# Gate and up weights in units of 4 row blocks by 512 columns, chunks in groups of four

## What was changed

Chunks of a gate and an up in turns become groups of four gate chunks and four up chunks, with a group of two and two at the end. A unit is 4 row blocks by 512 columns and serves half of the contraction of four chunks, so a group needs two units at once; unit 10 (the last 256 columns) keeps 8 row blocks by 256 columns. The first product on VectorE, (tanh + 1) times the gate, stands at the gate chunk and no longer at the up chunk, and `scr` has four places. Early units of the last tile are now those of 12 gate and 8 up chunks, ten units as before.

```diff
--- before.py
+++ after.py
@@ -32,7 +32,6 @@
 NCAST = 2
 NMIX = 14
 NPT = 6
-NEX = 10
 NDIR = 34
 LATE = [17, 19, 21, 22, 23, 25, 26, 28, 29, 31]
 SS1, R1, SS2, R2, SS3, R3, SSA, SL0, RL, SCA = (0, 4, 8, 12, 16, 20, 24, 28, 32, 36)
@@ -217,7 +216,11 @@
 
     def chunk(j, s):
 
-        return ("gu"[s % 2], s // 2) if s < 2 * NF else ("d", (s - 2 * NF) // 11, (s - 2 * NF) % 11)
+        if s < 40:
+            return "gu"[s % 8 // 4], 4 * (s // 8) + s % 4
+        return ("gu"[(s - 40) // 2], 20 + s % 2) if s < 2 * NF else ("d", (s - 2 * NF) // 11, (s - 2 * NF) % 11)
+
+    gu_units = lambda f: (f // 4 * 2, f // 4 * 2 + 1) if f < 20 else (10,)
 
 
 
@@ -238,6 +241,7 @@
         mn[mlast] += 1
 
     xload_at, early = {}, {}
+    is_early = lambda j, kind, f: j == J - 1 and f < (12 if kind == "g" else 8)
     for p in range(J + 2):
         for s in range(NSLOTS):
             now += 1
@@ -249,10 +253,13 @@
                 j, ck = p - 1, chunk(p - 1, s)
                 if ck[0] in "gu":
                     take_f((ck[0], j, ck[1]), s % 4)
-                    if ck[1] % 2 == 0 and j == J - 1 and ck[1] < NEX:
-                        early[ck[0], ck[1] // 2] = len(early)
-                    elif ck[1] % 2 == 0:
-                        f_loads.append([(j, ck[0], ck[1] // 2), (ck[0], j, ck[1] + 1), now + 2])
+                    if ck[1] % 4 == 0:
+                        last = min(ck[1] + 3, NF - 1)
+                        for i in gu_units(ck[1]):
+                            if is_early(j, *ck):
+                                early[ck[0], i] = len(early)
+                            else:
+                                f_loads.append([(j, ck[0], i), (ck[0], j, last), now + last - ck[1]])
                 else:
                     if ck[2] == 0:
                         for b in range(tiles[j]["nb"]):
@@ -296,7 +303,9 @@
     keeps = [i for i in range(NDIR) if i not in LATE] + [NDIR + u for u in LATE]
     order += [(f_loads[i][2] - 5, 1, i, ("keep", i)) for i in keeps]
     direct_at = {(0, (29, 30, 36, 39, 40, 41, 42, 43, 44, 45)[i]): i for i in range(2 * NFW)}
-    direct_at |= {divmod(f_loads[i - NFW][2] - 1, NSLOTS): i for i in direct[2 * NFW:]}
+    direct_at = {at: [i] for at, i in direct_at.items()}
+    for i in direct[2 * NFW:]:
+        direct_at.setdefault(divmod(f_loads[i - NFW][2] - 1, NSLOTS), []).append(i)
 
     def turns(of, i):
 
@@ -338,7 +347,7 @@
         biasT = sb("biasT", [128, 8, 256], BF16)
         biasS = sb("biasS", [128, 8, 16], BF16)
         biasN = sb("biasN", [64, 8, 64], BF16)
-        scr = sb("scr", [128, 2, 512])
+        scr = sb("scr", [128, 4, 512])
         gfin = sb("gfin", [128, D])
         gw = sb("gw", [128, 2, 4, 128], BF16)
         ident = sb("ident", [128, 128], BF16)
@@ -392,7 +401,10 @@
             if kind == "dn":
                 return w_d_r[:, 4 * i[1]:min(4 * i[1] + 4, NF), i[0] * 512:(i[0] + 1) * 512]
             if kind in "gu":
-                return w_gu_r[kind][:, :, i[0] * 256:(i[0] + 1) * 256]
+                if i[0] == 10:
+                    return w_gu_r[kind][:, :, 2560:2816]
+                q, kh = divmod(i[0], 2)
+                return w_gu_r[kind][:, 4 * kh:4 * kh + 4, 512 * q:512 * q + 512]
             if kind == "in":
                 return w_in_r[:, :, i[0] * 256:(i[0] + 1) * 256]
             if kind == "out":
@@ -655,19 +667,22 @@
                             pe.wait_ge(a_factor, 4)
                         for b in range(nb):
                             wait_taken(pe, ("t2", j, b))
-                    if j == J - 1 and f < NEX:
-                        n = early[ck[0], f // 2]
-                        pe.wait_ge(early_sem(n), early_count(n))
-                        place = early_place(n)
-                    else:
-                        if f % 2 == 0:
-                            f_loaded(j, ck[0], f // 2)
-                        place = fplace(fslot[j, ck[0], f // 2])
-                    wv = place.rearrange("p (k a c) -> p a k c", k=8, a=2)
+                    us = gu_units(f)
+                    places = []
+                    for n in us:
+                        if is_early(j, *ck):
+                            pe.wait_ge(early_sem(early[ck[0], n]), early_count(early[ck[0], n]))
+                            places.append(early_place(early[ck[0], n]))
+                        else:
+                            if f % 4 == 0:
+                                f_loaded(j, ck[0], n)
+                            places.append(fplace(fslot[j, ck[0], n]))
+                    kn = 8 // len(us)
+                    wv = [w.rearrange("p (k a c) -> p a k c", k=kn, a=16 // kn) for w in places]
                     t = f_free((ck[0], j, f))
                     for k in range(8):
-                        i = pe.matmul(psF[t][:, TS], lhsT=wv[:, f % 2, k, :], rhs=ffnT[:, k, TS], start=(k == 0),
-                                      stop=(k == 7))
+                        i = pe.matmul(psF[t][:, TS], lhsT=wv[k // kn][:, f % 4, k % kn, :], rhs=ffnT[:, k, TS],
+                                      start=(k == 0), stop=(k == 7))
                     i.then_inc(f_filled[t], 1)
                 else:
                     _, half, c = ck
@@ -871,9 +886,11 @@
                 if ck[0] == "g":
                     f = ck[1]
                     wait_ffilled(a, ("g", j, f))
-                    if NF * j + f >= 2:
-                        wait_ftaken(a, ("u", j, f - 2) if f >= 2 else ("u", j - 1, NF + f - 2))
-                    a.activation(out=scr[:, f % 2, TS], in_=psF[fbank(("g", j, f))][:, TS], func=AF.Tanh,
+                    if f >= 4:
+                        wait_ftaken(a, ("u", j, f - 4))
+                    elif j:
+                        wait_ftaken(a, ("u", j - 1, (20, 21, 18, 19)[f]))
+                    a.activation(out=scr[:, f % 4, TS], in_=psF[fbank(("g", j, f))][:, TS], func=AF.Tanh,
                                  scale=0.5).then_inc(a_tanh, 1)
 
             def square3(j, b):
@@ -1087,12 +1104,15 @@
             def feed_forward(j, s):
                 T, ck, TS = tiles[j], chunk(j, s), slice(0, tiles[j]["ntok"])
                 nb, nr = T["nb"], T["nr"]
-                if ck[0] == "u":
+                if ck[0] == "g":
                     f = ck[1]
-                    tg, tu, s0 = fbank(("g", j, f)), fbank(("u", j, f)), scr[:, f % 2, TS]
+                    tg, s0 = fbank(("g", j, f)), scr[:, f % 4, TS]
                     v.wait_ge(a_tanh, NF * j + f + 1)
                     v.scalar_tensor_tensor(out=s0, in0=s0, scalar=1.0, in1=psF[tg][:, TS], op0=ALU.add,
                                            op1=ALU.mult).then_inc(f_taken[tg], 1)
+                elif ck[0] == "u":
+                    f = ck[1]
+                    tu, s0 = fbank(("u", j, f)), scr[:, f % 4, TS]
                     wait_ftaken(v, ("g", j, f))
                     wait_ffilled(v, ("u", j, f))
                     if j == 0 and f % 4 == 2 and f // 4 < NFW and f // 4 in keeps:
@@ -1478,8 +1498,8 @@
                         g.tensor_copy(out=biasS[:], in_=biasT[:, :, 128:144]).then_inc(g_bias, 1)
                     if (p, s) in mixing_at:
                         cast_mixing(g, mixing_at[p, s])
-                    if (p, s) in direct_at:
-                        cast_direct(direct_at[p, s])
+                    for i in direct_at.get((p, s), []):
+                        cast_direct(i)
                     if p == J - 1 and s in early_at:
                         load_early(early_at[s])
                     if (p, s) in cast_at:
```

## The computation

```python
x = x + mix
xn = rms_norm(x, norm_ffn)
x = x + (jax.nn.silu(xn @ w_gate) * (xn @ w_up)) @ w_down   # 1024 -> 2816 -> 1024
```

## The kernel as it stood

| what | value |
|---|---|
| time, median of 2 runs | 3446.44 us (3379.72 and 3513.17) |
| profiled execution: its time | 3220.48 us |
| profiled execution: span of the slowest core | 3218.9 us (all cores: 3201.4 to 3218.9) |
| TensorE (PE) busy | 3032.5 us, 94% |
| VectorE (DVE) busy | 1717.0 us, 53% |
| ScalarE (ACT) busy | 1468.4 us, 46% |
| GpSimd (POOL) busy | 877.1 us, 27% |
| DMA, mean | 177 GB/s, 569.47 MB |

### Profiler output for the unedited kernel

One profiled execution on the slowest core, in us unless ns is written; L12 is line 12 of the kernel. 1 busy time (PEld: TensorE's weight loads), 2 busy tenths in 40 slices (PEclk: granted clock), 3 DMA queues, 4 the chain that ended last, 5 costly groups with the idle time before them and its releaser, 6 DMA issues.

```text
span 3218.9 us, 59121 instructions; the slowest of 8 cores (3201.4 to 3218.9 us)
## 1 busy us (share of the span) xinstructions
PE 3032.5 (94%) x18054; PEld 1500.8 (47%) x18054; DVE 1717.0 (53%) x2670; ACT 1468.4 (46%) x2675; POOL 877.1 (27%) x1487
## 2 busy tenths in 40 slices
PE   5498999999999999999999999999999999999985
PEld 2244444454444445444444545444444544445443
DVE  4454564555655465555646555654656555455432
ACT  4345263553627254362625446273534627354241
POOL 5223242322313122241312223141222213132141
PEclk9899999999999999999999999999999999999997
DMA  9998978646555553755555374564647465563976
GB/s 166 166 200 161 208 175 216 204 137 205 156 174 170 163 184 113 224 172 167 170 174 180 122 220 135 184 186 157 191 140 214 131 192 177 159 183 102 275 225 197
DMA packets 203534, 569.47 MB, mean 177 GB/s; under 512 B 21528, under 2 KB 67680, under 8 KB 203232
## 3 DMA queue, kind: packets, MB, share of 16 engines
q1 hardware_dynamic: 122048, 426.36, 45.0%
q0 software_dynamic: 79872, 138.52, 17.9%
q10 hardware_dynamic: 1312, 0.81, 0.1%
HBM read 529.90 MB, written 68.24 MB: 186 GB/s over the span
## 4 chain that ended last, share of the span: by engine, by line
PE 86%; DMA 5%; issue 3%; ACT 2%; DVE 2%; POOL 1%; SPq 1%; ACTq 0%; DVEq 0%; POOLq 0%
PE psF L669 36%; PE psF L685 18%; PE psM L703 13%; PE psM L823 7%; PE psM L715 4%; PE psM L752 3%; DMA fw<-wsc 3%; PE psO L783 2%; PE psM L644 2%; PE psM L724 1%; DMA fw<-w_up 1%; DMA mw<-w_out 1%; DVE X L1239 1%; PE psM L807 1%; ACT pT L995 0%
## 5 line engine op out<-in xcount | busy, mean ns | idle before, releaser
L669 PE MATMUL psF<-ffnT,fw 128*128 128x512 bf16 (+1 forms) x5744 | 1289.7, 374 | 25.1 <-DMA fw<-wsc 17.5
L669 PEld LDWEIGHTS psF<-ffnT,fw 128*128 128x128 bf16 x5744 | 544.6, 98 | 636.1 <-issue 36.4
L685 PE MATMUL psF<-fw,hT 128*128 128x512 bf16 (+1 forms) x2860 | 656.4, 380 | 5.0 <-DMA fw<-wsc 3.9
L703 PE MATMUL psM<-actT,mw 128*128 128x512 bf16 (+1 forms) x2176 | 492.7, 370 | 13.2 <-DMA mw<-w_in 7.0
L685 PEld LDWEIGHTS psF<-fw,hT 128*128 128x128 bf16 (+1 forms) x2860 | 275.0, 98 | 309.0 <-issue 12.8
L876 ACT ACTIVATE scr<-psF 128x512 f32<-128x512 f32 (+1 forms) x374 | 213.9, 572 | 430.1 <-PE psF L669 428.1
L1100 DVE SCALAR_TENSOR_TENSOR hT<-scr,psF 128x512 bf16<-128x512 f32 (+1 forms) x374 | 246.9, 660 | 261.0 <-PE psF L669 227.8
L1094 DVE SCALAR_TENSOR_TENSOR scr<-scr,psF 128x512 f32<-128x512 f32 (+1 forms) x374 | 245.3, 656 | 241.8 <-ACT scr L876 240.5
L703 PEld LDWEIGHTS psM<-actT,mw 128*128 128x128 bf16 x2176 | 206.9, 98 | 263.1 <-issue 21.9
L1308 POOL TENSOR_SCALAR st<-st 128x1 f32<-128x1 f32 (+1 forms) x195 | 49.1, 252 | 965.3 <-ACT xsb L1039 500.6
L995 ACT ACTIVATE pT<-psM 128x512 bf16<-128x512 f32 x464 | 252.0, 596 | 86.3 <-PE psM L752 82.6
(11 more groups left out here) (173 smaller groups left out, 3336.9 us busy)
## 6 DMA issues: line engine op xcount, KB each, us to landing
fw<-wsc SPq DMA_DIRECT2D x492, 512.0 KB, 5.6
mw<-wsc SPq DMA_DIRECT2D x234, 512.0 KB, 5.6
y_prompt<-X POOLq DMA_DIRECT2D x64, 512.0 KB, 8.1
tmp<-x_prompt POOLq DMA_DIRECT2D x56, 512.0 KB, 7.7
X<-x_prompt POOLq DMA_DIRECT2D x56, 512.0 KB, 5.3
wsc<-fw SPq DMA_DIRECT2D x27, 512.0 KB, 8.8
fw<-w_down POOLq DMA_DIRECT2D x17, 512.0 KB, 9.4
fw<-wsc SPq DMA_DIRECT2D x32, 256.0 KB, 3.1
```

The lines of the kernel that those rows point to most:

```text
L669: i = pe.matmul(psF[t][:, TS], lhsT=wv[:, f % 2, k, :], rhs=ffnT[:, k, TS], start=(k == 0), stop=(k == 7))
L685: i = pe.matmul(psF[t][0:nr, :], lhsT=hT[:, kf, b * 128:b * 128 + nr], rhs=wv[:, kf % 4, :], start=(kf == 0), stop=(kf == NF - 1))
L703: i = pe.matmul(psM[t][:, TS], lhsT=wv[:, m % 2, k, :], rhs=actT[:, k, TS], start=(k == 0), stop=(k == 7))
```

## Expected

TensorE, busy for 94% of the span, was taken as the bound. From 3446 us, -16 us at the start and +8 us for unit loads gave -8 us: 3438 us, range 3200 to 3500.

## On the chip

Slower: a run takes 4.4% more time than it did.

The changed kernel takes 3367.13 us (median of 11 runs, 3337.39 to 3824.09), the kernel before, run beside it, 3299.72 us (median of 10, 3216.22 to 3746.07). Both medians hold runs in which the cores of one die were disturbed, so the ratio, here and in the experiments, goes by the undisturbed ones: 1.0442, with a 95% interval of 1.0399 to 1.0486. The change makes the kernel 4.4% slower. The profiled execution took 3360.44 us, with a span of 3358.9 us on the slowest core.

What follows compares the result with a forecast made beforehand.

Steps and rivals of the forecast that it cites:

- a step that the prediction had set to zero: VectorE's first product, made at the gate chunk instead of the up chunk: claimed to cost nothing.
- The second step: Unit loads into the five-buffer ring: four chunks (7.2 us) to load instead of six; about 8 us added.
- The gain at the start: First 360 us, weight casts: TensorE waits of 6.4 us (up unit) and some 10 us (w_out) go; 16 us saved.
- The strongest way to the slower side: Stores of y_prompt delay unit copies: TensorE waits about 1 us per group, 80 us, so 3510 us; slower had 0.13.

## Review

### Why the prediction was wrong

The prediction was 3438 us with a range from 3200 to 3500 us and a chance of 0.73 for no change over 2%; the time came out 4.4% slower, a side that had a chance of 0.13. The median of 3367.13 us lies in the range only because that was drawn as wide as the scatter of the runs.

**The main cause of the slowdown is a step that the prediction had set to zero: that the earlier first product on VectorE costs nothing.** No reason was given for the zero. What changed was that product's place in an order. In the traces VectorE and ScalarE work off their lists in order. A tile is worked through in 66 slots of eight feed-forward matmuls each; in groups of four, slots 27 and 35 become gate chunks, and there ScalarE makes the tanh only after square roots and a table load (1.28 us), while VectorE, which now has the product of that tanh ahead of a scan, waits (4.76 us in the tile looked at). The scan, which began 0.4 us into slot 28 before, began 3.6 us in; the convolution and the copy behind it came late, TensorE stood idle in slots 32 and 33, and in about half of the tiles it had a lower clock after. Slots 32 to 38 of the 16 prompt tiles became 77.8 us longer, of 126.3 us on the span. With just these two of the 22 products of a tile made one slot later, slots 32 to 38 kept 12.2 us of it and the span was 73 us shorter than the changed kernel's (mean of six cores of one execution). With the product at the gate chunk in the old order of gate and up chunks in turns, the kernel took 1.005 times as long (1.001 to 1.009): the large loss needs the earlier product and the groups of four together.

**The second step, that units which come free in pairs leave four chunks for a load in place of six, was right in its mechanism; its term was mis-sized.** About 8 us were added for it; slots 11 to 13 and slot 65 became 31.6 us longer. With the old units, 8 row blocks by 256 columns, in the new order of chunks these stretches were only 2.0 us longer, and the ratio fell from 1.044 to 1.025. Slots 11 to 13 are a foretold place, chunks without mixing work between them, and the waits are those of a copy that outlasts four chunks: on one core the four lasted 6.9 us, and the copy for slot 12 took 12.4 us in the second tile, 10.1 in the third and 7.4 in the ninth. But 13.4 of the 21.2 us there fell in the second to the fourth tile, while the estimate was drawn from the quiet middle of the run; in the fifth to the fifteenth tile it was 5.3 us. The 10.4 us of slot 65, ahead of a tile's first group, were not foretold.

**The gain at the start, 16 us, did not come.** It counted a wait of 6.4 us for an up unit and 10 of 17.5 us for a unit of w_out, both read on one core. In the mean of the eight cores TensorE's waits for gate and up units in the first 360 us are 4.6 us before and 5.5 us after, and those for w_out 15.1 and 12.6 us: the wait for an up unit was that of the one core (0.7 us on one other). The casts did land sooner (gate units after 15.0 us in place of 19.8, up units after 10.1 in place of 13.6, means of the cores' medians), but the first gate chunk began only 1.8 us earlier, and slots 14 to 65 of the first tile were 9 us longer, 3.5 of them in slots 32 to 38 and 3.9 in slot 65.

**The strongest way to the slower side** was named as copies delayed by stores of y_prompt, 1 us at each of 80 groups. The direction was right, but this is not the main cause: with the old units back, most of the loss stayed. In the trace after the change the waits for units are 18 of up to 7.0 us from 360 to 3200 us, not 80 of 1 us. A tile's four stores are issued in slots 4 to 7 and the copy for slot 12 in slot 8, so the stores can have had part in the 21.2 us of slots 11 to 13; no run tells.

The Trainium skill, on the page "ScalarE: Activation LUTs" in "What ACT_TABLE_LOAD costs", gives about 1283 ns for a table load, and 1.38 us of drain on top for each switch. The trace agrees on the first, 1.28 us; it shows no drain of that length, as the tanh begins 2.46 us after the square roots do, of which the roots take 1.15 and the load 1.28. After the waits of slots 32 and 33 the granted clock was 0.55 over a stretch in which eight matmuls took 3.39 us, and 1.00 where they took 1.89. The Trainium skill, on the page "TensorE: Matmul & The Clock Gate" in "Part 1: The HAM clock gate", has two levels, 1.2 and 2.4 GHz; the trace's clock records, 0.5 and 1.0 of full speed, agree.

Not settled: some 23 us that stay when the old units are put back and the two products are made one slot later (ratio 1.0069, 1.0032 to 1.0106), most of them in slots 32 to 64. The trace of that kernel has 15.8 us of TensorE's waits for copies on ScalarE that the kernel before does not have; no run tested them.

### What to carry to other kernels

When an operation is moved to an earlier place in an engine's list, ask what it waits for there, and what stands behind it that could already run: an engine that is only half busy still sets the end if it is held up ahead of a chain that the busiest engine needs. Regrouping chunks shifts every neighbour in the list, so look at each slot in which a new chunk falls behind a table load. And a ring of buffers that come free in pairs has a shorter lead than its number of buffers says.

### What the runs showed of the hardware

Short waits of the busiest engine can cost more than their length: after about 1 and 1.8 us of idle time in slots 32 and 33, the granted clock of TensorE, which had been full through the middle of the kernel before, fell to its lower level, 0.5 of full speed, somewhere in slots 32 to 38 in 46 of 96 cases (16 tiles on six cores). Where it was low in slot 34 (41 cases), that slot was 1.7 us longer; in the other 55 it was as long as before the change. With the two products made one slot later the waits for the copy `ucb` were gone, and the clock fell there in none of the 96.

In one order of chunks, casting transfers of 4 row blocks by 512 columns landed sooner than those of 8 by 256 at the same size: gate units after 15.0 us in place of 21.9 and up units after 10.1 in place of 16.4 (means of the eight cores' medians), with 192270 DMA packets in place of 203534. The shape alone does not set it: 8 by 256 with gate and up chunks in turns took 19.8 and 13.6 us in the kernel before, and 12.9 and 10.3 us with the first product made at the gate chunk.
